# Sums of weight quarters made by ScalarE's negated copies and accumulating transfers instead of VectorE's additions

**Trace summary.** The page is one execution under the profiler, slowest core; times in us unless marked ns, Lnnn a source line. Parts: engine busy times, 40 slices in busy tenths (PEclk is TensorE's granted clock), DMA queues, the critical chain, the costliest instruction groups (busy, mean ns, idle before and its releaser), DMA issues. The chain is left out here.

```text
span 2406.1 us, 32318 instructions
## 1 busy us (share of the span) xinstructions
PE 2341.5 (97%) x12940; PEld 1934.7 (80%) x12940; DVE 1544.5 (64%) x2584; ACT 1002.7 (42%) x1626; POOL 278.9 (12%) x235
## 2 busy tenths in 40 slices
PE   8999999999998999999999899999999989999998
PEld 6888788998886667888988788988877767888886
DVE  5663577665346775776744588883347876888833
ACT  5333344333236664533432454452234454444421
POOL 1210010000014552100000300000112221000000
PEclk9999999999999999999999899999999999999999
DMA  4122123323341111233332123323221102232322
GB/s 156 53 88 70 62 88 97 105 96 97 97 143 49 49 40 53 87 98 105 101 103 92 53 80 105 106 86 100 96 95 53 53 18 86 90 106 97 99 90 74
DMA packets 59911, 205.62 MB, mean 85 GB/s; under 512 B 7953, under 2 KB 8209, under 8 KB 59505
## 3 DMA queue, kind: packets, MB, share of 16 engines
q1 hardware_dynamic: 57456, 193.37, 25.0%
q0 software_dynamic: 2304, 10.19, 1.3%
HBM read 201.44 MB, written 2.10 MB: 85 GB/s over the span
## 5 line engine op out<-in xcount | busy, mean ns | idle before, releaser
L657 DVE TENSOR_TENSOR weight_lo<-weight_raw,weight_hi 128x1024 fp32r<-128x1024 f32 (+3 forms) x292 | 366.5, 1257 | 319.6 <-ACT weight_hi L620 319.1
L674 PE MATMUL bank<-x_hi,weight_hi 128*128 128x512 f32 x1184 | 489.1, 413 | 14.3 <-DVE weight_lo L657 9.9
L676 PE MATMUL bank<-x_lo,weight_hi 128*128 128x512 f32 x1184 | 472.9, 399 | 0.0
L675 PE MATMUL bank<-x_hi,weight_lo 128*128 128x512 f32 x1184 | 472.7, 399 | 0.0
L620 ACT ACTIVATE weight_hi<-weight_raw 128x1024 fp32r<-128x1024 f32 (+3 forms) x292 | 297.2, 1020 | 387.5 <-PE bank L676 211.9
L674 PEld LDWEIGHTS bank<-x_hi,weight_hi 128*128 128x128 f32 x1184 | 225.7, 191 | 85.0 <-issue 22.6
L676 PEld LDWEIGHTS bank<-x_lo,weight_hi 128*128 128x128 f32 x1184 | 225.1, 190 | 54.6
L675 PEld LDWEIGHTS bank<-x_hi,weight_lo 128*128 128x128 f32 x1184 | 226.3, 191 | 50.6 <-issue 3.1
L792 POOL TENSOR_TENSOR square_sum<-square_sum,square 128x512 f32<-128x512 f32 x54 | 79.2, 1466 | 1327.5 <-ACT square L783 1326.0
L1036 PE MATMUL bank<-x_hi,weight_hi 128*128 128x256 f32 x480 | 135.5, 282 | 5.5 <-DVE ffn_c_gate L1151 2.7
L1037 PE MATMUL bank<-x_hi,weight_lo 128*128 128x256 f32 x480 | 135.4, 282 | 0.0
(11 more groups left out here) (537 smaller groups left out, 5365.7 us busy)
## 6 DMA issues: line engine op xcount, KB each, us to landing
weight_raw<-in_weights SPq DMA_DIRECT2D x332, 512.0 KB, 3.3
weight_raw<-in_weights SPq DMA_DIRECT2D x32, 384.0 KB, 3.1
nsa_bias<-in_alibi POOLq DMA_DIRECT2D x8, 512.0 KB, 4.1
residual<-in_x SPq DMA_DIRECT2D x8, 256.0 KB, 5.2
cmp_w<-in_cmp_w POOLq DMA_DIRECT2D x1, 2048.0 KB, 7.7
out<-weight_raw SPq DMA_DIRECT2D x6, 256.0 KB, 2.1
weight_raw<-in_weights SPq DMA_DIRECT2D x4, 304.0 KB, 2.9
ret_decay<-in_ret_decay POOLq DMA_DIRECT2D x1, 1024.0 KB, 5.2
```

The costliest lines, as they stand in the source:

```text
L657: e.tensor_tensor(k.w_lo[s % SLOTS][:, 0:n * c], k.raw_unit(u)[:, 0:n * c], k.w_hi[s % SLOTS][:, 0:n * c].bitcast(F32), SUB).then_inc(k.S[ ...
L674: e.matmul(bank, hi[:, i, :], x_hi[at], start=(at == 0), stop=False)
L675: e.matmul(bank, lo[:, i, :], x_hi[at], start=False, stop=False)
L676: product = e.matmul(bank, hi[:, i, :], x_lo[at], start=False, stop=(at == p.tiles - 1))
```

**Timings so far.**

| | before |
|---|---|
| time, median | 2407.47 us |
| the profiled execution's own time | 2407.94 us |
| its span | 2406.1 us |
| PE busy | 2341.5 us (97%) |
| DVE busy | 1544.5 us (64%) |
| ACT busy | 1002.7 us (42%) |
| POOL busy | 278.9 us (12%) |
| high part of a quarter (ACT, L615), one | 616 ns |
| low part of a quarter (DVE, L651), one | 682 ns |
| a sum of quarters (DVE, L1012), 160 in all | about 685 ns each |
| DMA queue of SyncE's loads | 193.37 MB, 25.0% of 16 engines |
| DMA queue of GpSimd's loads | 10.19 MB, 1.3% |

**Reference program.**

```python
# ffn_a, ffn_b: gated with silu
g, u = jnp.split(x @ w_gate_up, 2, axis=-1)
y = (silu(g) * u) @ w_down
# ffn_c, ffn_d: the same with a convolution over 3 tokens and gelu
g, u = jnp.split(x @ w_up, 2, axis=-1)
gc = conv_b + sum(conv_w[j] * shifted(g, j) for j in range(3))
y = (gelu(gc) * u) @ w_down
```

**Change tried.** ScalarE writes three copies of -b12 and one of -b21 with two activations. GpSimd then issues five transfers of 256 KB per pair that add to what stands in SBUF: b11 onto the copies for 5 and 6, b22 onto the copies for 6 and 7, all four from DRAM, and at last 6 onto 4, from SBUF. So 5 is now b11 - b12, 6 is 5 + b22 and 4 is 6 - b21, each of the opposite sign, 7 is b22 - b12 as before, and VectorE's additions behind the products become subtractions where the sign asks for it. The two weight units of a gate are laid out on the host so that each quarter is contiguous. The buffers of raw weights are released by the negated copies instead of the last sum.

```diff
-        w.wait_ge(k.S["combined"], f.summed(j, i))
-        return f.sums[SUMS.index(i)][:, :, :]
+    sem, value = f.summed(j, i)
+    w.wait_ge(k.S[sem], value)
+    return f.sum(i)
...
-def dve_sum(k, e, w, f, j, i):
...
-    e.tensor_tensor(own(i), x, y, op).then_inc(k.S["combined"], 1)
+def act_negate(k, e, w, f, j, half):
+    _, b12, b21, _ = f.quarters(k, j)
+    u = f.unit[j] + half
+    w.wait_ge(k.loaded[k.slot[u]], 16 * k.load[u])
+    if j:
+        w.wait_ge(k.S["weight_lo_ready"], f.made[preceding(j), 4])
+    if half == 0:
+        e.activation(f.sums[:, 0:3, :], b12.unsqueeze(1).broadcast_to([P, 3, T]), ACT.Copy, scale=-1.0).then_inc(k.S["negated"], 1)
+    else:
+        e.activation(f.sums[:, 3, :], b21, ACT.Copy, scale=-1.0).then_inc(k.S["negated"], 1)
+
+def pool_sums(k, e, w, f, j):
+    loaded = lambda half, i: k.dram["weights"][f.unit[j] + half, :, T * i:T * (i + 1)]
+    one_deep, two_deep = 16 * 2 * f.place(j), 16 * 3 * f.place(j)
+    w.wait_ge(k.S["negated"], f.negated(j, 0))
+    e.dma_start(f.sum(5), loaded(0, 0), accum_op=ADD).then_inc(k.S["sums_one_deep"], 16)
+    e.dma_start(f.sum(6), loaded(0, 0), accum_op=ADD).then_inc(k.S["sums_two_deep"], 16)
+    w.wait_ge(k.S["sums_two_deep"], two_deep + 16)
+    e.dma_start(f.sum(6), loaded(1, 1), accum_op=ADD).then_inc(k.S["sums_two_deep"], 16)
+    w.wait_ge(k.S["sums_one_deep"], one_deep + 16)
+    e.dma_start(f.sum(7), loaded(1, 1), accum_op=ADD).then_inc(k.S["sums_one_deep"], 16)
+    w.wait_ge(k.S["negated"], f.negated(j, 1))
+    w.wait_ge(k.S["sums_two_deep"], two_deep + 32)
+    e.dma_start(f.sum(4), f.sum(6), accum_op=ADD).then_inc(k.S["sums_two_deep"], 16)
...
 # act_fast
     act_mix(k, e, w, f, 3)
+    act_negate(k, e, w, f, 0, 0)
+    act_negate(k, e, w, f, 0, 1)
     feature(1, 0)
     feature(1, 1)
-    for j in QUARTERED[:-1]:
+    for j, following in zip(QUARTERED, QUARTERED[1:]):
         gate(j)
+        act_negate(k, e, w, f, following, 0)
         tap_gate(j)
         open_gate(j)
+        act_negate(k, e, w, f, following, 1)
...
 # dve_fast: the eight calls of dve_sum are gone; the products' sums become
-    add = lambda out, i, x: e.tensor_tensor(out, f.out(k, i), x, ADD).then_inc(k.S["bank_read"], 1)
+    add = lambda out, i, x: e.tensor_tensor(out, x, f.out(k, i), ADD).then_inc(k.S["bank_read"], 1)
+    take = lambda out, i, x: e.tensor_tensor(out, x, f.out(k, i), SUB).then_inc(k.S["bank_read"], 1)
...
 def pool_fast(k, e, w, stage):
+    for j in QUARTERED:
+        pool_sums(k, e, w, k.fast[stage], j)
...
 # sync_program
                 w.wait_ge(k.S["weight_lo_ready"], k.released[before][0])
-                w.wait_ge(k.S["combined"], k.released[before][1])
+                w.wait_ge(k.S["negated"], k.released[before][1])
```

More of the change, by code:

```diff
@@ L194 @@
 x_hi_ready x_lo_ready squared squares_summed x_squares_summed column_summed column_mean column_root column_ready row_spread row_ready
-opened product conv h_hi_ready h_lo_ready mix_sums mix_hi_ready mix_lo_ready combined snapped middle_by_dve taps_by_act o_hi_ready o_lo_ready out_stored
+opened product conv h_hi_ready h_lo_ready mix_sums mix_hi_ready mix_lo_ready negated sums_one_deep sums_two_deep snapped middle_by_dve taps_by_act o_hi_ready o_lo_ready out_stored
 tokens_by_act tokens_by_dve
@@ L257, in __init__ @@
                         f.read[j, i] = count
-                    self.released += [(f.made[j, 1], f.summed(j, 7)), (f.made[j, 3], f.summed(j, 4))]
+                    self.released += [(f.made[j, 1], f.negated(j, 0)), (f.made[j, 3], f.negated(j, 1))]
                     self.units += units
@@ L406, in fast_tiles @@
             with ExitStack() as mixing:
-                f.sums = [self.tile(f"{stage}_sum{i}", [P, 4, P], F32, mixing) for i in SUMS]
+                f.sums = self.tile(f"{stage}_sums", [P, len(SUMS), T], F32, mixing)
                 f.mix_hi, f.mix_lo = (self.tile(f"{stage}_mix_{n}", [P, 4, 3 * HALF], F32R, mixing) for n in ("hi", "lo"))
@@ L511, in place, with negated, sum @@
         return len(QUARTERED) * self.number + QUARTERED.index(j)
+    def negated(self, j, half):
+        return 2 * self.place(j) + half + 1
     def summed(self, j, i):
-        return len(SUMS) * self.place(j) + SUMS.index(i) + 1
+        if i in (5, 7):
+            return "sums_one_deep", 16 * (2 * self.place(j) + (i == 7) + 1)
+        return "sums_two_deep", 16 * (3 * self.place(j) + (i == 4) + 2)
+    def sum(self, i):
+        return self.sums[:, SUMS.index(i), :]
     def copied(self, j):
@@ L534, in quarters @@
     def quarters(self, k, j):
-        views = [k.raw_unit(self.unit[j] + half).rearrange("p (k c) -> p k c", k=4) for half in range(2)]
-        return [v[:, :, P * i:P * (i + 1)] for v in views for i in range(2)]
+        return [k.raw_unit(self.unit[j] + half)[:, T * i:T * (i + 1)] for half in range(2) for i in range(2)]
     def input(self, k, i, n):
@@ L628, in quarter @@
 def quarter(split, part):
-    return split[:, T * part:T * (part + 1)].rearrange("p (k c) -> p k c", k=4)
+    return split[:, T * part:T * (part + 1)]
 def wait_quarter(k, w, f, j, i):
@@ L995, in dve_mix_low @@
         e.tensor_tensor(out, part, high.bitcast(F32), SUB).then_inc(k.S["mix_lo_ready"], 1)
-def dve_sum(k, e, w, f, j, i):
[L1000 to L1008, removed]
-    if j:
-        w.wait_ge(k.S["weight_lo_ready"], f.made[preceding(j), i])
-        w.wait_ge(k.S["combined"], f.summed(preceding(j), 4))
-    e.tensor_tensor(own(i), x, y, op).then_inc(k.S["combined"], 1)
+def act_negate(k, e, w, f, j, half):
+    _, b12, b21, _ = f.quarters(k, j)
+    u = f.unit[j] + half
+    w.wait_ge(k.loaded[k.slot[u]], 16 * k.load[u])
+    if j:
+        w.wait_ge(k.S["weight_lo_ready"], f.made[preceding(j), 4])
[16 more added lines that the diff above has]
+    e.dma_start(f.sum(4), f.sum(6), accum_op=ADD).then_inc(k.S["sums_two_deep"], 16)
 def pe_gate(k, e, w, f, j):
@@ L1030, in pe_gate @@
             w.wait_ge(k.S["weight_lo_ready"], f.made[j, i])
-            hi, lo, out = quarter(k.w_hi[s % SLOTS], part), quarter(k.w_lo[s % SLOTS], part), f.out(k, i)
+            hi, lo = (quarter(t[s % SLOTS], part).rearrange("p (k c) -> p k c", k=4) for t in (k.w_hi, k.w_lo))
+            out = f.out(k, i)
             for m in range(4):
@@ L1150, in dve_fast @@
     c12, c22, c11, c21 = (f.gate[:, HALF * n:HALF * (n + 1)] for n in range(4))
-    add = lambda out, i, x: e.tensor_tensor(out, f.out(k, i), x, ADD).then_inc(k.S["bank_read"], 1)
-    further = lambda out, x, y: e.tensor_tensor(out, x, y, ADD).then_inc(k.S["middle_by_dve"], 1)
+    add = lambda out, i, x: e.tensor_tensor(out, x, f.out(k, i), ADD).then_inc(k.S["bank_read"], 1)
+    take = lambda out, i, x: e.tensor_tensor(out, x, f.out(k, i), SUB).then_inc(k.S["bank_read"], 1)
+    further = lambda out, x, y: e.tensor_tensor(out, x, y, SUB).then_inc(k.S["middle_by_dve"], 1)
     def second_bank(j):
@@ L1160, in second_bank @@
             w.wait_ge(k.S["middle_by_dve"], f.by_dve(preceding(j), "row"))
-        add(f.second[:, :], 6, f.kept(k, j, 1))
+        take(f.second[:, :], 6, f.kept(k, j, 1))
         add(c11, 2, f.kept(k, j, 1))
@@ L1175, in fourth_bank @@
         w.wait_ge(k.S["units_used"], f.filled[j, 3])
-        add(c21, 4, f.third[:, :])
+        take(c21, 4, f.third[:, :])
         w.wait_ge(k.S["row_ready"], ROW_OF[stage] + 1)
@@ L1238, in dve_fast @@
     dve_mix_low(k, e, w, f, 3)
-    dve_sum(k, e, w, f, 0, 5)
-    dve_sum(k, e, w, f, 0, 6)
     feature(1, 0)
-    dve_sum(k, e, w, f, 0, 7)
-    dve_sum(k, e, w, f, 0, 4)
     feature(1, 1)
-    for j, following in zip(QUARTERED, QUARTERED[1:]):
+    for j in QUARTERED[:-1]:
         gate(j)
-        dve_sum(k, e, w, f, following, 5)
-        dve_sum(k, e, w, f, following, 6)
         if chained:
@@ L1254, in dve_fast @@
         feature(j + 2, 0)
-        dve_sum(k, e, w, f, following, 7)
-        dve_sum(k, e, w, f, following, 4)
         feature(j + 2, 1)
@@ L1260, in dve_fast @@
     run(dve_feature(k, e, w, f.plain[0]))
-    dve_sum(k, e, w, f, HPAIRS - 1, 7)
-    dve_sum(k, e, w, f, HPAIRS - 1, 4)
     plain_tile(0)
@@ L3324, in lay_out @@
         rows = np.concatenate([w[P * i:P * (i + 1)] for i in tiles])
-        block = np.concatenate([rows[:, a:a + n_cols] for a, n_cols in pieces], axis=1).reshape(k, P, c).transpose(1, 0, 2)
-        weights[n, :, 0:k * c] = block.reshape(P, k * c)
+        block = np.concatenate([rows[:, at:at + wide] for at, wide in pieces], axis=1)
+        if len(pieces) > 1 and name in ("ffn_w_gate_up", "ffn_w_up_2"):
+            weights[n, :, 0:k * c] = block.reshape(k, P, 2, c // 2).transpose(1, 2, 0, 3).reshape(P, k * c)
+        else:
+            weights[n, :, 0:k * c] = block.reshape(k, P, c).transpose(1, 0, 2).reshape(P, k * c)
     w1 = np.zeros((P, CMP_BLOCK, 2, NSA_HD), np.float32)
```

**Outcome.** Slower: a run takes 3.3% more time than it did.

| | before | changed |
|---|---|---|
| time, median of 2 runs | 2407.47 us | 2485.86 us (2485.57 to 2486.14) |
| ratio, with its 95% interval | | 1.0326 (1.0281 to 1.037) |
| the profiled execution's own time; its span | 2407.94; 2406.1 us | 2486.14; 2484.3 us |
| PE busy, PE idle (span less busy) | 2341.5, 64.6 us | 2360.2, 124.1 us |
| DVE busy, ACT busy, POOL busy | 1544.5, 1002.7, 278.9 us | 1450.0, 1079.7, 455.5 us |

The kernel is 3.3% slower. VectorE did get 94.5 us of work less, ScalarE 77 us more. Of the 78.2 us of longer span, 59.5 us are idle time of TensorE and 18.7 us are busy time that grew although it has the same 12940 matmuls.

A forecast was written before the change was run, and what follows sets the result against it. TensorE was taken to bound the feed-forward stages, with later pairs' chains hidden. The 2407.5 us before plus 16 us, some 4 us late in the first pair of four stages, gave 2424 us, range 2404 to 2510.

The forecast's parts named there:

- VectorE's relief: In the feed-forward stages, removing VectorE's four sums, 2.7 us a pair and already behind TensorE, brings nothing by itself.
- the length of a link: One accumulating GpSimd transfer behind ScalarE's negation takes 4.5 us with issuing; plain ones landed in 3.0 us for 256 KB.
- it stays hidden, by about 2 us: In a middle pair, 11.3 us are left for sum 6's two transfers, 5.6 us each; sum 4's three get about the same.
- the first pair: At each stage's start, sum 6 is split by 2060.8, wanted at 2056.86: some 4 us late, 16 us in four stages.
- strongest way to the other side: Accumulating transfers take about 7 us: three overrun by 4 us in 36 later pairs, first pairs lose about 10 us: near 2590.

**Why the prediction was right in its range and wrong in its likeliest case.**

**The cause.** The changed kernel is 78 us slower because TensorE waits for sums that stand at the end of two or three accumulating transfers in a row. With the addition left out of the same five transfers, bytes, order and waits kept, the kernel took 2418.4 us in place of 2485.9 us; with one transfer less in front of sum 6 and of sum 4 and the same bytes moved (it leaves b22 out of sum 6), it took 2427.7 us; with all the transfers made onto a scratch tile and VectorE's sums kept, it took 2419.0 us. In that last kernel the first two feed-forward stages lost nothing, and the other two lost 13 us behind a wait of ScalarE's for the scratch tile, which the changed kernel doesn't have.

**Right: VectorE's relief is worth nothing.** The prediction said that TensorE is busy without a gap in these stages and that VectorE's sums are hidden behind it, so that taking them away brings nothing by itself. VectorE's busy time fell by 94.5 us, and no kernel that was run came out faster than before.

**Wrong: the length of a link**, that is of one transfer in the chain behind ScalarE's negation. The prediction gave 0.67 to a change of under 2% and 0.32 to a slowdown of more, and its sum was 2424 us. The measured 2485.9 us is inside the range of 2404 to 2510 us, but 62 us above the sum: the range held because it reached toward long transfers, not because the sum was right. The step that failed was "I estimate 4.5 us for one that also reads and adds its target, with the issuing". It was built on plain transfers of GpSimd, 3.0 us for 256 KB. The accumulating ones landed 5.4 to 6.0 us after the issue (medians by stage), and they were not alike. With the one for sum 5 in front the first link for sum 6 took 7.0 us in ffn_a and 9.0 us at the start of ffn_d; the second link took 3.7 us there, less than the estimate. The prediction took the transfers one by one. It didn't count what they cost the DMA engines: 1.61 us of all 16 for each, as much as a weight load of twice the bytes, so that five transfers and four loads fill 14.6 us of a pair of 21 us. Two in flight landed sooner when the loads beside them had half their bytes (5.4 in place of 5.8 us in ffn_d), and with three issued at once the median was 8.0 us. The Trainium skill, in "DMA: Bandwidth & Descriptors", section "Anatomy of one DMA — SWDGE (gpsimd) path", gives 2.0 us and the bytes at 436 GB/s for a transfer of GpSimd, which would be an estimate of 2.6 us here. No run agrees for an accumulating transfer: in the changed kernel those from DRAM took 3.6 us at least and 5.4 to 6.0 us as medians by stage, and the measurement decides. The Trainium skill, in "Collectives: The Full Stack", section "The bandwidth ceiling: the fold count and why AG ≠ RS ≠ AR", says of the reduce-scatter between cores that it runs at half the rate of a plain gather, because the add needs two source reads. It doesn't speak of transfers that a kernel issues; this case's 1.61 us against 0.73 us for the plain copy is near that factor, and its packets, 144 against 80, point the same way. No run here shows the reads themselves.

**Wrong: "it stays hidden, by about 2 us".** This was said of the chain of a later pair, any but a stage's first. The prediction allowed each of the two links of sum 6 in a later pair 5.6 us, 11.3 us in all. That limit was well placed, and the chain stood just at it: in ffn_a it took 11.6 us from the end of the negation to the split of sum 6 (423.9 to 435.5), by a long first link and a short second one. In ffn_a and ffn_b the later pairs lost 5 us a stage. In ffn_c and ffn_d, where the convolution delays the split that frees a weight buffer, a weight load fell together with the second link of sum 6, which then took up to 6.0 us in place of 3.7 us, or with the transfer for sum 7, which then took up to 7.8 us in place of 5.4 us. There the later pairs lost 18 us a stage. With half the bytes in the weight loads the later pairs' loss in all four stages fell from 45.6 to 11.7 us.

**Right in kind, too small: the first pair.** The prediction said that the first pair of a stage lacks the lead of the later ones. It gave each 4 us and the sum 16 us; it was 8.1 to 9.9 us and 35.4 us. With the two negations some 6 us earlier on ScalarE it fell to 0.5 to 1.6 us a stage and the kernel to 2449.1 us, so the lead of the chain is indeed what is short there. Sum 6 was forecast 9.5 us after the negation and came after 13.5 us in ffn_d.

**Missing: slower matmuls.** The sum had idle time only. Of the 78.2 us, 18.7 us are matmuls that took longer. Part of it is the clock: behind the wait of 7.40 us in ffn_d the granted clock was 0.50, the level of 1.2 GHz, at a place in the stage where it was 1.00 before. Part is the first matmul behind a wait, which took 0.36 us in ffn_a (at 437.10) at a granted clock of 1.00, in place of 0.28 us. How the 18.7 us divide was not worked out.

The prediction's strongest way to the other side, an accumulating transfer of about 7 us, which it priced at near 2590 us, named the right mechanism. Its 4 us in each of 36 later pairs, 144 us, was too much: the links of a chain are not equally long, and only 45.6 us came of it.

**What to carry to other kernels.**

An accumulating transfer was not a plain one with a free addition: price it by the DMA engines' time (here 1.61 us of all 16 engines for 256 KB, 2.2 times the plain copy's) and by what is in flight beside it, and count how many stand in a row before the engine that bounds the kernel. Work moved off an engine that isn't the bottleneck brings nothing, and if what takes its place has a longer latency, the lead that was enough before must be counted anew, above all for the first use in a stage. Fewer links in front of the sum that is wanted first (in a kernel that leaves one addition out), or an earlier start of the first pair alone, gave back 58 and 37 us of the 78. And where a transfer in such a chain meets the loads, look at the moment at which the load is issued: half a microsecond earlier or later went here with which sum came late.

**What the runs showed of the hardware.**

- The same bytes made 144 packets as an accumulating transfer and 80 as a plain copy, and GpSimd took 0.87 us to issue one, 1.2 us for a second right behind it, 1.6 us for a third; a plain copy took 0.54 us.
- An accumulating transfer within SBUF, issued when the last one from DRAM was near its landing (1.4 us ahead of it in the middle pair of ffn_a), landed in 3.3 us in ffn_a (median); those from DRAM, two at a time, in 5.5 us. Issued 0.5 us behind one from DRAM and 0.5 us ahead of another, in the kernel with one link less, the one within SBUF took 5.1 us in ffn_a and 6.9 us in ffn_d.
- Of two accumulating transfers from DRAM issued 0.5 us apart, the later one took longer: 5.6 and 6.5 us (medians in ffn_a) for the first two of a pair, 3.7 and 5.4 us for the next two.
- A weight load of 512 KB issued 0.4 to 0.7 us behind an accumulating transfer of 256 KB went with 5.2 to 6.0 us for that transfer; issued 1.2 to 1.6 us behind, with 3.7 to 3.9 us.
